# Merge turns 1 to 3: four k groups of the gate products by seven products each, with two of the four weight sums per group made by accumulating DMAs

**Trace summary.** The page is one execution under the profiler, slowest core; times in us unless marked ns, Lnnn a source line. Parts: engine busy times, 40 slices in busy tenths (PEclk is TensorE's granted clock), DMA queues, the critical chain, the costliest instruction groups (busy, mean ns, idle before and its releaser), DMA issues.

```text
span 2040.2 us, 26364 instructions
## 1 busy us (share of the span) xinstructions
PE 2027.8 (99%) x9204; PEld 1678.7 (82%) x9204; DVE 1858.9 (91%) x1897; ACT 1267.5 (62%) x1474; POOL 87.6 (4%) x80
## 2 busy tenths in 40 slices
PE   9999999999999999999999999999999999999998
PEld 7888888888888888888888888888888888888886
DVE  7999999999999798887689999799999999999997
ACT  7666666666666556666556556466666666666664
POOL 0000000000000000000000000000000000000000
PEclk9999999999999999999999999999999999999999
DMA  8578777787877455554536575655878777877773
GB/s 301 206 211 259 230 236 246 227 236 227 246 247 235 157 186 183 198 177 157 183 134 227 189 243 182 211 186 192 242 223 250 244 232 211 260 225 240 247 231 127
DMA packets 222143, 441.03 MB, mean 216 GB/s; under 512 B 7648, under 2 KB 7824, under 8 KB 221936
## 3 DMA queue, kind: packets, MB, share of 16 engines
q1 hardware_dynamic: 202112, 401.64, 56.1%
q0 software_dynamic: 19744, 38.28, 11.3%
q10 hardware_dynamic: 208, 0.08, 0.0%
HBM read 400.13 MB, written 2.10 MB: 197 GB/s over the span
## 4 chain that ended last, share of the span: by engine, by line
PE 98%; DVE 1%; ACT 0%; DMA 0%; issue 0%; SPq 0%; ACTq 0%; DVEq 0%
PE ps L765 16%; PE ps L767 16%; PE ps L766 16%; PE ps L778 12%; PE ps L780 12%; PE ps L779 12%; PE ps L1002 2%; PE ps L1003 2%; PE ps L1001 2%; PE ps L1050 2%; PE ps L1052 2%; PE ps L1051 2%; PE ps L856 1%; PE ps L834 0%; DMA xres<-in_x 0%; PE ps L1169 0%
## 5 line engine op out<-in xcount | busy, mean ns | idle before, releaser
L1788 DVE TENSOR_TENSOR w_lo<-raw,w_hi 128x1024 fp32r<-128x1024 f32 x280 | 337.9, 1219 | 7.2 <-ACT w_hi L1356 4.9
L1356 ACT ACTIVATE w_hi<-raw 128x1024 fp32r<-128x1024 f32 x280 | 290.8, 1053 | 72.6 <-PE ps L767 54.0
L1356 ACT ACTIVATE w_hi<-sums 128x1024 fp32r<-128x1024 f32 x160 | 169.8, 1063 | 204.8 <-PE ps L767 71.4
L1788 DVE TENSOR_TENSOR w_lo<-sums,w_hi 128x1024 fp32r<-128x1024 f32 x160 | 195.3, 1222 | 33.8 <-ACT w_hi L1356 31.1
L765 PE MATMUL ps<-w_hi,hT_hi 128*128 128x512 f32 x536 | 208.8, 390 | 0.0
L767 PE MATMUL ps<-w_hi,hT_lo 128*128 128x512 f32 x536 | 208.5, 389 | 0.0
L766 PE MATMUL ps<-w_lo,hT_hi 128*128 128x512 f32 x536 | 208.5, 389 | 0.0
L1788 DVE TENSOR_TENSOR more_lo<-raw,more_hi 128x1024 fp32r<-128x1024 f32 x140 | 169.2, 1219 | 6.6 <-ACT more_hi L1356 5.6
L765 PE MATMUL ps<-w_hi,xT_hi 128*128 128x512 f32 x424 | 170.1, 401 | 0.0
L1356 ACT ACTIVATE more_hi<-raw 128x1024 fp32r<-128x1024 f32 x140 | 146.4, 1054 | 32.6 <-PE ps L767 23.8
L767 PE MATMUL ps<-w_hi,xT_lo 128*128 128x512 f32 x424 | 165.7, 391 | 0.0
(11 more groups left out here) (366 smaller groups left out, 5007.4 us busy)
## 6 DMA issues: line engine op xcount, KB each, us to landing
raw<-in_ffn_w_up SPq DMA_DIRECT2D x88, 1024.0 KB, 5.5
raw<-in_ffn_w_down SPq DMA_DIRECT2D x88, 1024.0 KB, 5.3
raw<-in_ffn_w_gate SPq DMA_DIRECT2D x87, 1024.0 KB, 5.4
raw<-in_w_in SPq DMA_DIRECT2D x80, 1024.0 KB, 5.0
xres<-gate_buf POOLq DMA_DIRECT2D x72, 512.0 KB, 5.5
raw<-in_w_out SPq DMA_DIRECT2D x16, 1024.0 KB, 5.1
raw<-in_w_proj_dil SPq DMA_DIRECT2D x8, 1024.0 KB, 5.5
raw<-in_w_proj_fox SPq DMA_DIRECT2D x8, 1024.0 KB, 5.2
```

Of the source, the lines that this page charges most:

```text
L1356: nc.scalar.activation(slot_hi(place, offset), src, ACT.Copy).then_inc(hi_ready, 1)
L1788: nc.vector.tensor_tensor(slot_lo(place, offset), step_source(r)[0], slot_hi(place, offset).bitcast(F32), ALU.subtract).then_inc(lo_ready, 1)
```

**Starting point.**

| | before |
|---|---|
| time, median of 3 runs | 2041.95 us (2041.85 to 2042.55) |
| span of the profiled execution | 2040.2 us |
| PE busy | 2027.8 us (99%) |
| DVE busy | 1858.9 us (91%) |
| ACT busy | 1267.5 us (62%) |
| POOL busy | 87.6 us (4%) |
| granted TensorE clock | 0.9 or more of full speed in all 40 slices |
| DMA, 1145 to 1229 us (a turn of the merge) | share 0.62, 207 GB/s |
| PE, DVE, ACT busy in the same 84 us | 84.00, 78.26, 46.78 us |
| all waits of PE for another engine, 1000 to 1450 us | 0.7 us, once, for a slab of turn 1 |

**Computes.**

```python
D_MODEL, SEQ, D_DIL, D_FOX, D_FF = 2048, 256, 1024, 1024, 5632

def reference(x, ...):
    x = x + 0.5 * swiglu(rmsnorm(x, ffn1_norm), ffn1_w_gate, ffn1_w_up, ffn1_w_down)
    h = rmsnorm(x, mix_norm)
    proj = h @ w_in
    q_d, k_d, v_d, q_f, k_f, v_f, f_logit, g_d, g_f = jnp.split(proj, split_points, axis=-1)
    ...
    merged = (jax.nn.sigmoid(g_d + b_gate_dil) * (y_dil @ w_proj_dil)
              + jax.nn.sigmoid(g_f + b_gate_fox) * (y_fox @ w_proj_fox))
    x = x + merged @ w_out
    x = x + 0.5 * swiglu(rmsnorm(x, ffn2_norm), ffn2_w_gate, ffn2_w_up, ffn2_w_down)
    return rmsnorm(x, final_norm)
```

**Patch.** In turns 1 to 3 all four k groups go by seven products; the slabs of direct products are gone. A turn has 28 slabs of gates instead of 25. The signs of one gate's sums are turned (`rstd_n` puts them right), so that two of the weight sums can be made by adding in place: T1 is accumulated by a DMA of GpSimd onto the "up" block in `raw`, T4 onto the "gate" block, and VectorE makes T3 and T2 alone. The order of the seven products, their PSUM banks and the times at which the buffers in `raw` come free are set accordingly. A fourth set of token sums is made in turn 0, between the attention slots; its tiles need room, for which the table and the small tiles are moved. The diff, cut to its core:

```diff
@@ -80,14 +80,14 @@
 MERGE_FIRST = 2 * WIDE + 2 * HALF_W
 
 
-M_PAIR_AT, M_PAIR_GROUPS, M_PAIR_LOADS = (0, 9, 18), (0, 1, 2), ((0, 1), (3, 4), (6, 7))
-M_DIRECT_AT, M_DIRECT_GROUP, M_DIRECT_LOADS = (7, 16), 3, (2, 5)
-M_PROJ_AT, M_PROJ_LOADS, M_DOWN_AT, MERGE_STEP, MERGE_LOADS = 25, 8, 33, 41, 16
-
-M_FREE = (-6, -4, -2, 0, 5, 7, 9, 14, 16, 18, 23, 25, 27, 29, 31, 33)
-M_PAIRS, M_SUMS, M_COMBINED = 3, 12, 5
-
-M_THIRD, M_SPLIT_COUNT = 2, (1, 3, 2)
+M_PAIR_AT, M_PAIR_GROUPS, M_PAIR_LOADS = (0, 7, 14, 21), (0, 1, 2, 3), ((0, 1), (2, 3), (4, 5), (6, 7))
+M_PROJ_AT, M_PROJ_LOADS, M_DOWN_AT, MERGE_STEP, MERGE_LOADS = 28, 8, 36, 44, 16
+
+M_FREE = (-6, -4, -2, 0, 6, 7, 13, 14, 20, 21, 27, 28, 30, 32, 34, 36)
+M_PAIRS, M_SUMS, M_COMBINED = 4, 8, 5
+
+M_THIRD, M_FOURTH, M_SPLIT_COUNT = 2, 3, (1, 3, 2, 4)
+M_SUM_ORDER, M_SUM_AT = (0, 1, 3, 2), (5, 11, 13, 15)
 
 M_TOKENS_AT = M_PROJ_AT + 3
 MERGES = NN - 1
...
@@ -112,6 +112,8 @@
 PRODUCTS = (("sum", T3), ("gate", 0), ("sum", T1), ("sum", T2), ("up", 1), ("sum", T4), ("gate", 1))
 
 SUM_PLACE = {T3: 0, T2: 0, T1: 1, T4: 1}
+
+M_PRODUCTS = (("gate", 1), ("sum", T3), ("sum", T2), ("gate", 0), ("up", 1), ("sum", T1), ("sum", T4))
 SUMS_STEP = 4 * PAIRS
 SUMS = SUMS_STEP * STEPS
 
...
@@ -425,21 +425,23 @@
 
     merge_sums = (merge_sum_0[:, :, :], merge_sum_1[:, :, :])
 
-    def third_sums(x):
-
-
-        return x[:, :, :].rearrange("p (g a b) c -> p g a b c", a=2, b=2)[:, 0:3, :, 0, P:2 * P]
+    def unread(x):
+
+        return x[:, :, :].rearrange("p (g a b) c -> p g a b c", a=2, b=2)[:, :, :, 0, P:2 * P]
 
     def merge_source(r):
 
         kind, which, o = merge_slab(r)
         if kind == "paired":
-            what, part = PRODUCTS[o]
+            what, part = M_PRODUCTS[o]
+            up_l, gate_l = M_PAIR_LOADS[which]
+            if what == "sum" and part in (T3, T2):
+                return merge_sums[part == T2], None
             if what == "sum":
-                return merge_sums[SUM_PLACE[part]], None
-            l = M_PAIR_LOADS[which][what == "gate"]
+                return raw[:, (up_l if part == T1 else gate_l) % LOADS, (part == T4)::2, :], None
+            l = gate_l if what == "gate" else up_l
             return raw[:, l % LOADS, part::2, :], l
-        l = M_DIRECT_LOADS[which] if kind == "direct" else M_PROJ_LOADS + o // 2
+        l = M_PROJ_LOADS + o // 2
         return raw[:, l % LOADS, o % 2 * 2:o % 2 * 2 + 2, :], l
 
     ident = tab[:, C_ID:C_ID + P]
...
@@ -1249,62 +1255,40 @@
                 hid, base, used = q * TT + HID["mix"], q * NN + ADDED["mix"], q * (2 * TT)
 
                 def of_pair(p, s):
-                    if p != M_THIRD:
-                        return lambda j: (merge_hi[:, p, s, j], merge_lo[:, p, s, j])
-                    if s == S4:
-                        return lambda j: (fourth_hi[:, j], fourth_lo[:, j])
-                    return lambda j: of_x(CT * s + 2 * j, 1)
+                    if p == M_THIRD:
+                        return lambda j: of_x(CT * s + 2 * j, 1)
+                    if p == M_FOURTH:
+                        return lambda j: (fourth_hi[:, s, j], fourth_lo[:, s, j])
+                    return lambda j: (merge_hi[:, p, s, j], merge_lo[:, p, s, j])
 
                 def of_tile(p, odd, t):
                     return lambda j: of_x(CT * M_PAIR_GROUPS[p] + 2 * j + odd, t)
 
                 def seven(p):
                     for o, (bank, lhs) in enumerate((
-                            (M7, of_pair(p, S3)), (M1, of_tile(p, 0, 0)), (M5, of_pair(p, S1)),
-                            (M6, of_pair(p, S2)), (UP0, of_pair(p, S4)), (GATE + 1, of_tile(p, 1, 1)),
-                            (GATE, of_tile(p, 1, 0)))):
+                            (M_GATE, of_tile(p, 1, 0)), (M_M7, of_pair(p, S3)), (M_M6, of_pair(p, S2)),
+                            (M_M1, of_tile(p, 0, 0)), (M_UP0, of_pair(p, S4)), (M_M5, of_pair(p, S1)),
+                            (M_GATE + 1, of_tile(p, 1, 1)))):
                         yield o
                         product(place, M_PAIR_AT[p] + o, bank, lhs, p == 0, p == M_PAIRS - 1)
-
-                def gate_directly():
-                    for o in range(2):
-                        slab(place, M_DIRECT_AT[0] + o, (GATE, GATE + 1), of_x,
-                             CT * M_DIRECT_GROUP + 2 * o, False, False)
-
-                def up_directly():
-                    for o in range(2):
-                        offset = M_DIRECT_AT[1] + o
-                        hi_w, lo_w = slot_hi(place, offset), slot_lo(place, offset)
-                        pe.wait_ge(lo_ready, place.slab(offset + 1))
-                        for j in range(2):
-                            for t, bank in ((0, UP0), (1, UP1)):
-                                hi, lo = of_x(CT * M_DIRECT_GROUP + 2 * o + j, t)
-                                acc = ps[:, bank, :]
-                                begin = o == 0 and j == 0 and t == 1
-                                end = o == 1 and j == 1 and t == 1
-                                nc.tensor.matmul(acc, hi, hi_w[:, j], start=begin, stop=False)
-                                nc.tensor.matmul(acc, hi, lo_w[:, j], start=False, stop=False)
-                                done = nc.tensor.matmul(acc, lo, hi_w[:, j], start=False, stop=end)
-                        done.then_inc(slab_done, 1)
 
                 pe.wait_ge(merge_combined, q * M_COMBINED)
                 pe.wait_ge(merge_s_lo, M_SPLIT_COUNT[0])
                 for o in seven(0):
-                    if o == 1:
+                    if q > 0 and o == 1:
+                        pe.wait_ge(gated, used + 2 * TT)
+                    if o == 2:
                         pe.wait_ge(gated, used + TT)
-                    if o == 5:
+                        pe.wait_ge(added, base)
+                    if q == 0 and o == 4:
                         pe.wait_ge(gated, used + 2 * TT)
-                        pe.wait_ge(added, base)
-                gate_directly()
-                pe.wait_ge(merge_s_lo, M_SPLIT_COUNT[1])
-                for o in seven(1):
-                    pass
-                up_directly()
-                for o in seven(M_THIRD):
-                    pass
+                for p in range(1, M_PAIRS):
+                    pe.wait_ge(merge_s_lo, M_SPLIT_COUNT[p])
+                    for o in seven(p):
+                        pass
                 for g, banks in enumerate((A, B)):
 
-                    pe.wait_ge(merge_combined, q * M_COMBINED + (1, 3)[g])
+                    pe.wait_ge(merge_combined, q * M_COMBINED + (1, 2)[g])
                     for o in project(place, M_PROJ_AT + g * HALF_W, g, banks):
                         if M_PROJ_AT + g * HALF_W + o + 1 == M_TOKENS_AT:
                             pe.wait_ge(merge_combined, q * M_COMBINED + 4)
...
@@ -1668,7 +1652,13 @@
                 src, l = merge_source(offset)
                 if l is None:
                     kind, pair, o = merge_slab(offset)
-                    act.wait_ge(merge_summed, q * M_SUMS + 4 * pair + PRODUCTS[o][1] + 1)
+                    part = M_PRODUCTS[o][1]
+                    if part == T1:
+                        act.wait_ge(merge_t1_added[pair], (q + 1) * 16)
+                    elif part == T4:
+                        act.wait_ge(merge_t4_added[pair], (q + 1) * 16)
+                    else:
+                        act.wait_ge(merge_summed, q * M_SUMS + 2 * pair + (part == T2) + 1)
                 else:
                     act.wait_ge(raw_landed[l % LOADS], place.landed(l))
                 act.wait_ge(slab_done, place.slab(offset - MIX_RING + 1))
...
@@ -1726,13 +1717,36 @@
             pool.dma_start(f_raw[:, :, :], in_w[:, :, F_COL:G_COL]).then_inc(forget_landed, 16)
             pool.dma_start(f_bias[:, :], b_forget.broadcast_to([P, HEADS])).then_inc(forget_landed, 16)
             pool.memset(f_abs[0:1, 0, 0:1], 0.0).then_inc(down_copied, 2)
-            for j in range(2 * (STEPS - 1)):
+
+            def add_down(j):
+
                 for n in range(NN):
                     pool.wait_ge(down_copied, j * NN + n + 3)
                     if j > 0:
                         pool.wait_ge(down_added[n], j * 16)
                     pool.dma_start(xres[:, :, n * CH:(n + 1) * CH], gate_buf[:, n % 2],
                                    accum_op=ALU.add).then_inc(down_added[n], 16)
+
+            def merge_add(q, p):
+
+                place, (up_l, gate_l) = merge_place(q), M_PAIR_LOADS[p]
+                up, gate = raw[:, up_l % LOADS], raw[:, gate_l % LOADS]
+                pool.wait_ge(merge_summed, q * M_SUMS + 2 * p + 1)
+                pool.wait_ge(raw_landed[gate_l % LOADS], place.landed(gate_l))
+                pool.dma_start(up[:, 0::2, :], gate[:, 0::2, :], accum_op=ALU.add)\
+                    .then_inc(merge_t1_added[p], 16)
+                pool.wait_ge(merge_summed, q * M_SUMS + 2 * p + 2)
+                pool.wait_ge(lo_ready, place.slab(M_PAIR_AT[p] + 1))
```

(179 more changed lines are left out.)

1 line of the change is left out of this document (added).

**After the run.** New time over old: 1.0189, so slower.

The changed kernel takes 2080.76 us against 2042.08 us: 38.7 us more, a ratio of 1.0189 (95% interval 1.0177 to 1.0201). TensorE has fewer matmuls to do, but it now waits, which it did only once, for 0.7 us, from 1000 to 1450 us before.

What follows compares the result with a forecast made beforehand. TensorE sets the time, VectorE close behind, fed through a ring of four. Waits of 12 us minus 4.1 saved, and a fourth token sum against two fewer weight sums, gave +8 us: 2050 us, range 2040 to 2062.

Steps and rivals of the forecast that it cites:

- two of the costs: In turns 1 to 3: TensorE's waits for VectorE's passes, 2.5 us a turn, and for T4's DMA loop, 4 to 6 us.
- The saving: TensorE in the turns: 6 matmuls fewer in each of three, 0.227 us each, 4.1 us, all on the path.
- VectorE's pace: Four pairs back to back: 9 passes, 10.3 us a pair against TensorE's 9.5; a wait of 2.5 us a turn.
- The fourth set of token sums: Extra token sum: about 3 us, partly absorbed, set against two weight sums fewer in the attention stage.
- the sum of 8 us: Whole kernel: waits of 3 x 4 = 12 us, minus 4.1, and a fourth token sum against two weight sums fewer.
- T4's loop: Split, T4's transfer and rounding, next T2, next split: 10.1 us, or 11 to 12; waits then 4 to 6 us.
- quiet transfer: T4's accumulating DMA landing in 5.5 us, like earlier transfers, without slowing or the issue's own time on top.
- Contention: DMA engines in the turns: two accumulations and two 1 MB loads ask 12.1 us a pair, so slowing is likely.
- the ring: The only four slots through which weight blocks reach TensorE in the turns; slab readiness was counted from it.

**Why the prediction was wrong.**

**The direction was right, and two of the costs were rightly named; the size was wrong, and a third cost was missing.** 2050 us was forecast, with 2062 as the upper end; it took 2080.76. The cost over the kernel before was put at 8 us and was 38.7.

**The main cause of the outcome is the dependence of TensorE's weight feed on the two accumulating DMAs.** With neither of them the changed kernel took 2049.0 us, so they cost 31.7 of the 38.7 us. Without T4's it took 2064.4 us, so T1's alone costs 15.4; without T1's it took 2060.5, so T4's alone costs 11.5. That is 26.9 us: the two together cost 4.8 us more than their sum, so they do not hide each other but make each other worse. For T4 it is not the bytes by themselves: with its transfer issued as before, but onto an idle buffer, and nothing waiting for it, the kernel took 2059.8 us, no more than without the transfer. For T1 no run kept the bytes and dropped the dependence; there the dependence is read from the chain of waits below, and a part of its cost may be that it slows the loads. Two transfers also cost more than the passes of VectorE that they save: with both sums moved back to VectorE, 24 passes more, the kernel took 2070.6 us.

**The saving.** 6 matmuls fewer in each of three turns, 0.227 us each, were put at 4.1 us. The 18 matmuls are gone (9204 to 9186), and the pace of those that remain is the same where they run undisturbed. This step holds.

**VectorE's pace.** It was argued that, without the direct blocks between the pairs, VectorE needs 10.3 us a pair against 9.5 on TensorE, and TensorE waits 2.5 us a turn, so a turn is 2.5 - 1.4 = 1.1 us longer. With both transfers away a pair took 10.2 us on VectorE and a turn 85.9 us against 84.1: 1.8 us longer. The step holds, a little small. The fourth set of token sums was put at about 3 us, partly absorbed, and the sum of 8 us leaves nothing of it. In that kernel the first turn's end comes 4.7 us later, 2.9 more than the usual 1.8. The chain of waits ahead of turn 1 goes through the rounding and the split of the fourth sums, so the 2.9 us are probably theirs; no run shows them alone. Together these are 8.3 us. The profiled executions differ by 8.2 us (spans of 2048.4 and 2040.2), the medians by 6.9.

**The step that failed first: the size of T4's loop, 4 to 6 us of waits a turn.** T4's transfer starts after the split of the pair's first slab, and T4's rounding, the next T2 and the next split follow it. This loop was put at 10.1 us with a quiet transfer of 5.5 us, and at 11 to 12 with a slower one; the sum then used 4 us of waits a turn, the lower end of its own 4 to 6. The mechanism was as forecast: the chain of waits of the changed kernel goes round this loop in every turn. Its size was wrong. The 5.5 us were those of transfers onto the residual in the first and second feed-forward block; in the turns T4's took 5.6 to 9.8 us, 7.9 in the median, and the rest of the loop 5.2 us instead of 4.6. Where the chain went round it, the loop was 11.4 to 15.0 us long, against 10.2 us from pair to pair on VectorE without the transfers, and TensorE was idle for 28.2 us in the three turns, 9.4 a turn. With T1's transfer left out T4's took 5.9 us, the loop 11.2 us, TensorE was idle for 15.1 us, 5.0 a turn, and the kernel took 2060.5 us: so the waits of the loop alone are within the 4 to 6 us that were priced. What was mis-sized is the loop with T1's transfer beside it.

Contention had been named: each pair asks for 12.1 us of the sixteen DMA engines. (A load of 1024 KB is 1.05 MB as the page counts them, so 2.99 us and not 2.85, and the sum is about 12.4.) That is more than a pair's 9.5 to 10.3 us and stands at the upper end of the loop that was priced, so 12 us was the case to expect and not the worst one. Between 1074 and 1100 us the DMA share was 0.98. It is no strict lower bound, though: with T4's transfer on the idle buffer, the same traffic, the T2 sums followed each other in 11.1 to 12.6 us from the second pair of a turn on.

**The step that was missing: the chain through T1.** The buffers in `raw` are four. A block can be loaded only when a split has freed its buffer, T1's transfer can start only when the block has landed, and T1's rounding only when the transfer has. With T4's transfer left out this chain ended last: 9.1 us for the load, 10.4 for the transfer, 23.6 us in all from split to TensorE, and that kernel was still 15.4 us slower than the one without either. The prediction counted T1's transfer as traffic for the DMA engines, but put no price on anything that waits for it. It put none on slower loads either; in the turns those of the gate weights went from 5.0 to 6.7 us to landing, and back to 5.1 when T1's transfers were left out.

**The clock.** It was given no price. After TensorE's longest waits in the changed kernel the clock fell: the timeline of PE shows 2.86 us of idle time before a product in turn 1, and about 1 us later matmuls that start 0.43 us after one another instead of 0.23 (PE, start us, us, line, idle before it):

```profile
1102.64 0.50 PE L784 MATMUL ps<-w_hi,xT_hi 128*128 128x512 f32 x1 [2.86 <-DVE w_lo L2328]
...
1105.57 0.63 PE L785 MATMUL ps<-w_lo,xT_hi 128*128 128x512 f32 x1
1106.00 0.63 PE L786 MATMUL ps<-w_hi,xT_lo 128*128 128x512 f32 x1
1106.42 0.63 PE L784 MATMUL ps<-w_hi,xT_hi 128*128 128x512 f32 x1
```

In the windows view, 1105.0 to 1107.2 us has a granted clock of 0.56 and 1103.5 to 1106.9 us one of 0.50, the lower level of 1.2 GHz. Idle time accounts for 27.5 us (28.2 - 0.7) of the 42.8 us that have to be explained (38.7 and the 4.1 saved). PE's busy time rose by 10.4 us although 4.1 us of matmuls are gone; those 14.5 us are matmuls at the slower pace, and beginnings of products, where the records' overlap hides short waits. About 30 matmuls in the turns start 0.43 us before the next instead of 0.23, which makes some 6 us; the rest was not divided further. With both transfers left out, or both sums on VectorE, the clock in the turns is 1.00. The Trainium skill, "TensorE: Matmul & The Clock Gate", section "Wait — 56ns, not 53.3ns?", states starts 426.7 ns apart for 512 columns at 1.2 GHz; the rows above agree, with 0.43 us.

**What to carry to other kernels.**

Moving a sum from a busy engine to an accumulating DMA is cheap only where nothing near waits for the sum: price it as a link of the chain, with the time to landing under the load of that very stage, and add up how many slabs of work the ring holds against it. Here four slabs of 1.36 us stood against transfers of 6 to 10 us, and VectorE's 1.14 us a pass was the better price, though with both sums on VectorE the kernel was still 28 us slower than before the change. Where the sum of demands on the DMA engines exceeds the period of the loop, expect a loop of about that sum and not one with a quiet transfer; and follow every buffer that the new transfer reads or holds back to the load that fills it.

**What the runs showed of the hardware.**

An accumulating DMA of 512 KB within SBUF took 4.6 us at the least from issue to landing (onto the idle buffer) and 5.5 us in the median of the 72 onto the residual. In the turns of the changed kernel the medians were 7.1 us (T1) and 7.9 us (T4). With T1's left out T4's took 5.9 us. The reverse does not hold: with T4's left out T1's still took 7.0 us in the median, and with T4 summed by VectorE 9.7 us, with 10.9 us as the longest, although only loads of 1 MB ran beside them. The Trainium skill, "DMA: Bandwidth & Descriptors", section "Anatomy of one DMA — SWDGE (gpsimd) path", has a fit of 2.0 us plus the bytes over 436e3; for 512 KB an estimate by it is 3.2 us. No accumulation of this case was that fast, and the measurement decides.

In four of the kernels TensorE had twelve waits of 2.3 to 4.1 us in the turns, and matmuls at 0.43 us from start to start came with the end of each wait or within 1.5 us of it. One wait of 2.3 us, in the kernel with T4 alone summed by VectorE, was not followed by any, and neither were the many waits of up to 1.7 us in the kernel with both sums on VectorE, 21.3 us of idle time in all: the granted clock stayed at 1.00 in both.
